# Seven block products for keys and values in the second layer's attention, and a rotation moved from GpSimd to ScalarE and VectorE

### What does this kernel compute?

```python
ql, kl, vl, ... = in_proj_split(h_l @ w_in)      # 256 tokens
qc, kc, vc, ... = in_proj_split(h_c @ w_in)      # 256 context tokens; qc unused in the last layer
def apply_rope(x, cos, sin):                     # only the first 256 tokens of q and k
    x1, x2 = x[..., :half], x[..., half:]
    return concatenate([x1 * c - x2 * s, x1 * s + x2 * c], axis=-1)
def diff_attend(q, k, v, lam):
    s = einsum('bqhcd,bkhcd->bchqk', q, k) * 64 ** -0.5
    p = softmax(s, axis=-1)
    return einsum('bhqk,bkhe->bqhe', p[:, 0] - lam * p[:, 1], v)
```

### What does the change do?

In the second layer, keys and values of heads 2 to 7 are made in pairs by seven products of four chunks each (42 products on 256 columns or the like); queries, which need only 256 tokens, stay plain (steps 8 and 9 of a pair, eight chunks each). GpSimd forms the weight sums of these six jobs and no longer takes part in the layer's rotation: ScalarE copies the four quarter blocks of 32 partitions to their places (`turned_halves`), and VectorE multiplies by the sine in `rope`. The copies are put behind the squares of the step before the head. The products have a fixed place in steps 2 to 13 (`part` 0 is behind the scores, 1 behind the turn, 2 behind the values), and gate pieces one in steps 13 to 15. A product waits for the copy or the addition before it in its bank.

```diff
+SEVEN_FILL = [{... as before ...},
+              {2: ("1q8 1q9", "1k1 1k2 1k6", "1k5 1k7 1k4 1k3"), 3: ("1v1 1v2", "1v6 1v5", "1v7"), 4: ("1v4 1v3", "2q8", ""),
+               5: ("2q9", "2k1 2k2", "2k6"), 6: ("2k5", "2k7", "2k4 2k3"), 7: ("2v1 2v2", "2v6", "2v5"),
+               8: ("2v7", "2v4 2v3", "3q8"), 9: ("3q9", "3k1", "3k2"), 10: ("3k6 3k5", "3k7", "3k4 3k3"),
+               11: ("3v1", "3v2", "3v6"), 12: ("3v5", "3v7", "3v4"), 13: ("3v3", "", "")}]
+GATE_FILL = {13: (0, 4, 0), 14: (3, 2, 0), 15: (3, 2, 0)}
...
         def paired(l, h):
-            return l == 0 and h >= 2
+            return h >= 2
...
 # GpSimd
-                    rotated(h)
+                    if l == 0:
+                        rotated(h)
...
 # ScalarE
+                def turned_halves(h):
+                    if paired(l, h):
+                        act.wait_ge(c_ad, adds_until(job_for(l, h, "k"), 2))
+                    act.wait_ge(roped, 8 * l + h)
+                    act.drain()
+                    for src, dst in ((32, 0), (0, 32), (96, 64), (64, 96)):
+                        last = copy(qkt[dst:dst + 32, :, :], qk_of(l, h)[src:src + 32, :, 0:S])
+                    last.then_inc(rot, 1)
...
                     if s >= 2:
                         squares_of(s - 2)
+                    if l and h < 7 and qt == 1:
+                        turned_halves(h + 1)
...
 # TensorE
                 def product_of(job, step):
                     t = SEVEN_JOBS[job][2]
+                    if step in (1, 6, 7, 4, 8, 9):
+                        pe.wait_ge(kept["att"], 6 * l + 6)
+                        if copies_until(job, step) > 1:
+                            pe.wait_ge(c_cp, copies_until(job, step) - 1)
+                    elif adds_until(job, step) > 1:
+                        pe.wait_ge(c_ad, adds_until(job, step) - 1)
+                    X, Y = PS[4][:, 0:S], PS[5][:, 0:S]
+                    if step in (8, 9):
+                        key = seven_keys(job)[step - 8]
+                        w = tile(key)
+                        for c in range(KC):
+                            last = mm(X, w[:, c, :], xnT[:, c, 0:nt], start=c == 0, stop=c == KC - 1)
+                        give(last, key)
+                        return
...
 # VectorE, rope(h)
+                    if h and l:
+                        V.tensor_tensor(qkt[:, :, :], qkt[:, :, :], cs(C_SIN), ALU.mult)
                     V.tensor_tensor(both[:, :, 0:S], both[:, :, 0:S], cs(C_COS), ALU.mult)
                     dve.drain()
-                    V.tensor_tensor(both[:, :, 0:S], both[:, :, 0:S], qkt[:, :, :], ALU.add).then_inc(roped, 1)
+                    V.tensor_tensor(both[:, :, 0:S], both[:, :, 0:S], qkt[:, :, :],
+                                    ALU.subtract if h and l else ALU.add).then_inc(roped, 1)
...
-                    if h < 7 and qt == nq - 1 and (l == 1 or h == 1):
-                        rope(h + 1)
                     seven_added(s, 1)
                     if s:
                         out_of(s - 1)
+                    if h < 7 and qt == nq - 1 and (l == 1 or h == 1):
+                        rope(h + 1)
```

More of the change, by code:

```diff
@@ L278 @@
         "BS": ((0, 2304, S),), "BV": ((0, 2560, S),)}
-SEVEN_JOBS = [(0, p, t) for p in (1, 2, 3) for t in "qkv"] + [(0, 0, "a"), (0, 0, "s")]
-SEVEN_FILL = {4: ("1q1 1q2", "1q6 1q5", "1q7"), 5: ("1q4 1q3", "1k1 1k2", "1k6"), 6: ("1k5", "1k7", "1k4 1k3"),
[7 rows of a table removed]
+SEVEN_JOBS = [(0, p, t) for p in (1, 2, 3) for t in "qkv"] + [(0, 0, "a"), (0, 0, "s")] + \
+    [(1, p, t) for p in (1, 2, 3) for t in "qkv"]
+SEVEN_FILL = [{4: ("1q1 1q2", "1q6 1q5", "1q7"), 5: ("1q4 1q3", "1k1 1k2", "1k6"), 6: ("1k5", "1k7", "1k4 1k3"),
[11 rows of a table added]
+GATE_FILL = {13: (0, 4, 0), 14: (3, 2, 0), 15: (3, 2, 0)}
 ROWS_AT = (8, 9, 10, 12, 13, 14, 16, 17, 18, 20, 21, 22, 24, 25, 26, 28)
@@ L299, in seven_keys, with seven_of, steps_until, copies_until @@
         pair = [("att", l, 2 * p + i, t) for i in range(2)]
-    return pair + [("sevensums", l, p, t, k) for k in range(2)]
-def seven_of(s, part):
-    return [(SEVEN_JOBS.index((0, int(x[0]), x[1])), int(x[2])) for x in SEVEN_FILL.get(s, ("",) * 3)[part].split()]
+    return pair if (l, t) == (1, "q") else pair + [("sevensums", l, p, t, k) for k in range(2)]
+def seven_of(l, s, part):
+    return [(SEVEN_JOBS.index((l, int(x[0]), x[1])), int(x[2])) for x in SEVEN_FILL[l].get(s, ("",) * 3)[part].split()]
+SEVEN_ORDER = [x for l in range(2) for s in sorted(SEVEN_FILL[l]) for part in range(3) for x in seven_of(l, s, part)]
+def steps_until(kinds, job, step):
+    return sum(x[1] in kinds for x in SEVEN_ORDER[:SEVEN_ORDER.index((job, step)) + 1])
+def copies_until(job, step):
+    return steps_until((1, 6, 7, 4, 8, 9), job, step)
+def adds_until(job, step):
+    return steps_until((2, 5, 3), job, step)
+def copies_of(l):
+    return sum(x[1] in (1, 6, 7, 4, 8, 9) for x in SEVEN_ORDER if SEVEN_JOBS[x[0]][0] <= l)
+def adds_of(l):
+    return sum(x[1] in (2, 5, 3) for x in SEVEN_ORDER if SEVEN_JOBS[x[0]][0] <= l)
 MIXER = ["A0q", "A0k"] + list(WIDE) + [f"A{_i}{_t}" for _i in (1, 2, 3) for _t in "qkv"]
@@ L426, in weight_tiles @@
                     col(("dt", l), wi, SSD_DT, 64)
-        for h in range(8 if l else 2):
+        for h in range(2):
             for n, t in enumerate("qkv"):
@@ L582, in build @@
         mT1, = carve(flat_of(mT), (KC, S))
-        t_all = [quarter(1024 * k, flat_of(mT)) for k in (1, 2, 3)] + [xnT[:, 0:4, S:T]]
-        t_first = [quarter(0, flat_of(mT)), quarter(0), t_all[0]]
+        t_all = [[quarter(1024 * k, flat_of(mT)) for k in (1, 2, 3)] + [xnT[:, 0:4, S:T]],
+                 [hT[:, 0:4, S:T], hT[:, 4:8, S:T], quarter(1024, flat_of(mT)), xnT[:, 0:4, S:T]]]
+        t_first = [quarter(0, flat_of(mT)), quarter(0), t_all[0][0]]
         beside_yz = [yz[:, 4 * i:4 * i + 4, S + P * m:S + P * m + P] for i in range(4) for m in range(2)]
@@ L744, in paired, with job_for @@
         def paired(l, h):
-            return l == 0 and h >= 2
-        def job_for(h, t):
-            return SEVEN_JOBS.index((0, h // 2, t))
+            return h >= 2
+        def job_for(l, h, t):
+            return SEVEN_JOBS.index((l, h // 2, t))
         def qk_of(l, h):
@@ L758, in seven_done @@
             if step in (1, 2, 7):
-                eng.wait_ge(c_pe, 3 * job + (1, 2, 7).index(step) + 1)
+                eng.wait_ge(c_pe, steps_until((1, 2, 7), job, step))
+            elif step in (8, 9):
+                made(eng, seven_keys(job)[step - 8])
             else:
@@ L925, in rotated @@
                     if paired(l, h):
-                        pool.wait_ge(c_cp, 4 * job_for(h, "k") + 4)
-                        pool.wait_ge(c_ad, 3 * job_for(h, "k") + 1)
+                        pool.wait_ge(c_cp, copies_until(job_for(l, h, "k"), 4))
+                        pool.wait_ge(c_ad, adds_until(job_for(l, h, "k"), 2))
                     else:
@@ L971, in _ @@
                 for h in range(1, 8):
-                    if l == 0 and h % 2 == 1 and h < 7:
+                    ahead = "" if h % 2 == 0 or h == 7 else "q" if l == 0 else "k" if h > 1 else ""
+                    for t in ahead:
                         pool.drain()
-                        sums_of_weights(seven_keys(job_for(h + 1, "q")), 4, c_ws)
+                        sums_of_weights(seven_keys(job_for(l, h + 1, t)), 4, c_ws)
                         pool.drain()
-                    rotated(h)
-                    if l == 0 and h % 2 == 1 and h < 7:
+                    if l == 0:
+                        rotated(h)
+                    if h % 2 == 1 and h < 7:
                         pool.drain()
-                        for t in "kv":
-                            sums_of_weights(seven_keys(job_for(h + 1, t)), 4, c_ws)
+                        for t in "v" if ahead == "k" else "kv":
+                            sums_of_weights(seven_keys(job_for(l, h + 1, t)), 4, c_ws)
                         pool.drain()
@@ L1375, in seven_copied @@
                 def seven_copied(s, part):
-                    for job, step in seven_of(s, part) if l == 0 else ():
-                        if step in (1, 6, 7, 4):
+                    for job, step in seven_of(l, s, part):
+                        if step in (1, 6, 7, 4, 8, 9):
                             seven_done(act, job, step)
-                            i, m = {1: (0, 0), 6: (0, 1), 7: (1, 1), 4: (1, 0)}[step]
+                            i, m = {1: (0, 0), 6: (0, 1), 7: (1, 1), 4: (1, 0), 8: (0, 0), 9: (1, 0)}[step]
                             scale = HD ** -0.5 if SEVEN_JOBS[job][2] == "q" else 1.0
@@ L1391, in _ @@
                           accum_out=cola[:, s % 4, 2 + c:3 + c]).then_inc(u_ex["att"], 1)
-                    direct = h < (7 if l else 1)
+                    direct = h < 1
                     if direct and l == 1 and qt == 1:
@@ L1420, in _ @@
                 for n in range(2 if l == 0 else 0):
```

(76 more changed lines are left out.)

### Where does the old version spend its time?

How to read it: one execution, slowest core, us unless ns; L and a number is a source line. 1 busy time by engine, 2 the same in 40 slices (tenths; PEclk the granted TensorE clock), 3 DMA queues, 4 the chain that set the end, 5 groups by cost and what they waited for, 6 DMA issues and landing times.

```text
span 2649.8 us, 39911 instructions
## 1 busy us (share of the span) xinstructions
PE 2608.3 (98%) x15266; PEld 2037.7 (77%) x15266; DVE 1568.6 (59%) x2636; ACT 786.9 (30%) x1812; POOL 1152.9 (44%) x918
## 2 busy tenths in 40 slices
PE   8999999999999999999999999999999999999998
PEld 7779994555555777888778888876666677899998
DVE  1437835777778577867859660126766733666253
ACT  2430103665656333200021210014555422201210
POOL 4018870333323545455415553401221222586885
PEclk9999999999999999999999999999999999999999
DMA  9437666434341223234455523264443322287653
GB/s 284 97 112 201 186 196 180 109 91 112 106 109 42 55 72 88 80 96 119 120 159 171 163 84 91 83 184 117 109 111 103 96 72 56 78 222 214 172 168 120
DMA packets 519310, 333.10 MB, mean 126 GB/s; under 512 B 15328, under 2 KB 485712, under 8 KB 518864
## 3 DMA queue, kind: packets, MB, share of 16 engines
q1 hardware_dynamic: 507888, 298.19, 40.0%
q0 software_dynamic: 10784, 31.46, 4.9%
q10 hardware_dynamic: 448, 0.89, 0.1%
HBM read 328.11 MB, written 2.38 MB: 125 GB/s over the span
## 4 chain that ended last, share of the span: by engine, by line
PE 88%; DVE 4%; issue 2%; ACT 2%; DVEq 1%; POOL 1%; PEld 1%; POOLq 0%; PEldq 0%; DMA 0%; ACTq 0%
PE ps L1859 43%; PE ps L1495 23%; PE ps L2216 3%; PE ps L2013 2%; PE ps L2038 2%; PE ps L2050 2%; PE ps L1990 1%; PE ps L2029 1%; PE ps L2155 1%; PE ps L2181 1%; PE ps L2213 1%; POOL TMP L932 1%; PE ps L1815 1%; PE ps L2320 1%; PE ps L1976 0%
## 5 line engine op out<-in xcount | busy, mean ns | idle before, releaser
L1495 PE MATMUL ps<-xnT,W 128*128 128x512 f32 (+1 forms) x1760 | 651.6, 526 | 1.8 <-DVE TMP L2793 0.8
L1495 PEld LDWEIGHTS ps<-xnT,W 128*128 128x128 f32 x1760 | 330.8, 190 | 290.0 <-issue 258.8
L1859 PE MATMUL ps<-TMP,W 128*128 128x128 f32 (+1 forms) x2848 | 482.3, 319 | 3.8 <-DVE TMP L2660 1.7
L899 POOL TENSOR_TENSOR W<-W 128x512 f32<-128x512 f32 x148 | 210.7, 1424 | 611.5 <-DMA W<-in_w_mlp 245.8
L1859 PEld LDWEIGHTS ps<-TMP,W 128*128 128x128 f32 x2848 | 422.9, 191 | 35.9 <-issue 3.9
L1859 PE MATMUL ps<-BIG,W 128*128 128x128 f32 (+1 forms) x2736 | 437.3, 314 | 0.5 <-DVE BIG L2672 0.3
L1859 PEld LDWEIGHTS ps<-BIG,W 128*128 128x128 f32 x2736 | 391.4, 191 | 27.6 <-issue 1.0
L1859 PE MATMUL ps<-xnT,W 128*128 128x128 f32 (+1 forms) x2032 | 324.2, 311 | 0.0
L1859 PEld LDWEIGHTS ps<-xnT,W 128*128 128x128 f32 x2032 | 288.7, 191 | 18.9 <-issue 0.6
L1007 ACT ACTIVATE TMP<-ps 128x512 f32<-128x512 f32 (+3 forms) x217 | 97.7, 457 | 624.8 <-PE ps L1859 399.6
L901 POOL TENSOR_TENSOR W<-W 128x512 f32<-128x512 f32 x148 | 211.0, 1426 | 25.6 <-issue 4.7
(11 more groups left out here) (388 smaller groups left out, 3317.7 us busy)
## 6 DMA issues: line engine op xcount, KB each, us to landing
W<-in_w_in SPq DMA_DIRECT2D x188, 512.0 KB, 4.3
W<-in_w_mlp SPq DMA_DIRECT2D x128, 512.0 KB, 4.0
W<-in_ada_w SPq DMA_DIRECT2D x96, 512.0 KB, 4.3
BIG<-cs_rows POOLq DMA_DIRECT2D x96, 256.0 KB, 4.8
W<-in_w_ssd_o SPq DMA_DIRECT2D x32, 512.0 KB, 4.6
W<-in_w_gate SPq DMA_DIRECT2D x22, 512.0 KB, 6.3
W<-in_w_up SPq DMA_DIRECT2D x22, 512.0 KB, 4.1
W<-in_w_down SPq DMA_DIRECT2D x16, 512.0 KB, 3.8
```

The source lines that it names most:

```text
L899: nc.gpsimd.tensor_tensor(w1[:, 0:K, :], wb[:, 0:K, :], wb[:, K:2 * K, :], ALU.add)
L1495: last = mm(dst, w[:, c, 0:m], rhs(k), start=k == 0, stop=k == total - 1)
L1859: done = mm(PS[bank][:, third + half * H:third + half * H + H], w[:, at + c, :], x[:, c, :], start=first and opens and c == 0, stop=last a ...
```

### What were the times without the change?

| | before |
|---|---|
| median of 3 runs | 2649.8 us (2647.96 to 2651.41) |
| the profiled execution | 2651.65 us, span 2649.8 us |
| TensorE busy | 2608.3 us (98%) |
| VectorE / ScalarE / GpSimd busy | 1568.6 / 786.9 / 1152.9 us |
| 2115 to 2310 us: TensorE busy | 193.13 of 195 us |
| the same stretch: VectorE / ScalarE / GpSimd busy | 78.44 / 49.95 / 59.36 us |

### What was predicted before the run?

TensorE was taken to bound the second layer's attention at full clock; 10 us saved against 12 to 13 us lost to waits, after credits for gate pieces and the last head, gave 2651.5 us, between 2644 and 2659 us.

### Faster or slower?

Run time stayed within half a per cent, up by 0.38%.

The kernel after takes 2660.81 us (median of 6 runs, 2657.35 to 2661.6) against 2648.94 us before (6 runs, 2647.64 to 2651.41). The ratio is 1.0038, 95% interval 1.0028 to 1.0049: slower by 0.4%. The span of the profiled execution is 2658.5 us.

What follows compares the result with a forecast made beforehand.

Steps and rivals of the forecast that it cites:

- rotation chain: Second layer, from the end of an odd step's scores: exponentials, copies, squares, quarter moves, VectorE operations, ending near 11.1 us.
- the low clock: Second layer's attention: TensorE taken at full clock from a 20 us mid-stage stretch; no loss to a lower clock counted.
- a gain in the last head: Step 13 and last head: gate pieces filled in and less waiting leave 12 to 13 us lost; no own figure.
- TensorE work saved by the products: Keys and values of three head pairs in the second layer: seven products each save some 10 us on TensorE.
- waits for the rotation, steps 3, 5, 7, 9, 11, 13: TensorE idle before the next head's scores: about 1, 1, 2.7, 2.7, 2 and 3.3 us, 12.7 us in all.
- products waiting for the one PSUM bank that ScalarE copies out: Back-to-back products in the one copied bank wait for ScalarE, about 2 us together.
- four moves: ScalarE's quarter moves after the squares: from 6.6 to near 8.8 us, as two copies of 512 columns took 1.08 us.

### Why was the prediction right or wrong?

The prediction was 2651.5 us, between 2644 and 2659 us, most likely within 0.2% of the kernel before; the measured change is from 2648.94 to 2660.81 us, 0.4% slower, an outcome to which it gave a chance of 0.27. The mechanism it named, scores that wait for a rotation chain longer than TensorE's work, was the right one and made most of the lost time. Its sum was too small by 10 us, two thirds of it in two terms: the low clock, which it put at nothing, and a gain in the last head, which had no figure and did not come.

"The stage" here is the second layer's attention from the scores of step 2 to the first gate matmul behind the last values. A step is one of the two tiles of asking tokens of a head; behind an odd step come the scores of the next head, which need its rotation.

The main cause is that the scores of heads 2 to 7 wait for a rotation that now ends a serial chain through ScalarE and VectorE, while the products leave TensorE less work to cover it: these waits are 14.7 of the 18.6 us in which TensorE is idle in the stage, against 1.9 us idle before and no wait for scores. With the rotation left out for these heads and all else kept, the kernel took 2642.76 us. With the seven products kept and the rotation back on GpSimd it took 2649.18 us; with the rotation moved and the products left plain, 2648.52 us. Each half of the change alone is level with the kernel before; together they cost 12 us. The products shorten TensorE's odd steps from about 12.1 us of work behind the scores to between 5.3 us (step 13: 6.33 us busy, less 1.06 us of scores) and 10.5 us (step 3, likewise), and the next scores start 8.8 to 11.6 us after the scores before them ended, as the rotation's chain allows.

Term by term, for the stage, with the predicted and the measured size:

| term | predicted | measured |
|---|---|---|
| TensorE work saved by the products | 10 us | 8.4 us |
| waits for the rotation, steps 3, 5, 7, 9, 11, 13 | 12.7 us (1, 1, 2.7, 2.7, 2, 3.3) | 14.7 us (1.0, 1.1, 2.8, 2.9, 2.0, 4.9) |
| products waiting for the one PSUM bank that ScalarE copies out | 2 us | 1.7 us |
| the last head and the gates | a gain without a figure; 3 us by the remainder | idle time outside the two rows above 2.2 us, against 1.9 us in all before: no gain |
| low clock | none | 3.5 us lost |

The measured column adds up: 14.7 + 1.7 + 3.5 + 0.3 us lost, less 8.4 us saved, is the 11.8 us by which the stage is longer.

- The step with the largest miss is the clock. The prediction read full clock off a stretch in which TensorE was busy for 20 of 20 us, and kept it for a stage into which it put 12.7 us of waits. After 2.86 us of idle time before step 10, and again after 4.9 us before step 14, the granted clock stood at 0.50 for a few microseconds; the two products of step 10 took 5.34 us, and 3.65 us with the rotation left out. Over the stage TensorE was busy 144.96 us, against 141.48 us for the same work without the rotation and its waits. With three heads turned a step earlier only one such stretch was left, behind 3.16 us of idle time, and the busy time was 143.30 us. So the low clock came with the waits, though not with every one of this length (below).
- The Trainium skill, page "TensorE: Matmul & The Clock Gate", section "HAM oscillation — how this bites in real kernels", describes a wait between bursts of matmuls that puts the clock back, so that the next burst starts at the lower level. The trace shows this behind 2.86, 3.16 and 4.9 us of idle time, but not behind 2.80 and 2.95 us.
- The second step that failed is the credit for the last head. In its words, "gate pieces filled into step 13 and less waiting in the last head" are what brought 14.7 us lost down to "12 to 13", and by the forecast itself (2651.5 us, 1.7 us above the 2649.8 us known then) down to 11.7 us. No row stood behind it. TensorE was idle for 1.9 us in the whole stage before, so less waiting could give no more than that, and the last head came out with as much idle time as before.
- The waits for the rotation were sized well in steps 3, 5, 7, 9 and 11, though four moves took 2.54 us and not the 2.2 us taken from copies out of PSUM. In step 13 the wait was 4.9 us, not 3.3: TensorE's work, gate pieces included, was 5.3 us (4.8 in the sum), but the rotation ended some 10.2 us after the scores and not 8.1, since the sine and cosine products took 1.62 and 1.75 us instead of 0.69 us each, while GpSimd made weight sums for the merge.
- The Trainium skill, page "SBUF — State Buffer", section "Who interferes with whom", says that a VectorE `tensor_tensor` with both inputs in SBUF contends with GpSimd's reads. The trace agrees: 1.62 and 1.75 us beside the sums, 0.69 and 0.68 us in step 9, where GpSimd was idle.
- The work saved was 8.4 us, not 10: a product takes 1.73 us only inside a run, and up to 1.98 us behind a break. That breaks account for all of the missing 1.6 us was not shown. The prediction's own terms (14.1 and 14.3 us for a pair's keys and values, 12.2 and 12.5 us for their products) give 11.1 us for three pairs; it took 10 without saying why. Its 14.1 us is not four times the 3.63 us it quotes for half a head's keys (14.5 us), but four times the 3.53 us from one start to the next.
- Taken together: 1.6 us less saved, 2.0 us more waiting before scores, 3.5 us of low clock and about 3 us of credit that did not come, less 0.3 us at the bank, make the 10 us.

What stays open: with the products kept and GpSimd turning the heads, 8 us of saved work still gave no time, since 9.3 us of idle time took its place. The profile of that run names 4.1 us before scores, 2.2 us for turned probabilities, 2.4 us for the bank and the last values. Whether another order of the three engines would keep the 8 us was not tried.

### What carries over to other kernels?

Work taken off the bottleneck engine is only won where that engine was the last to be ready. Lay the shortened step beside the longest serial chain of the other engines in the same step, and count the difference as idle time: it is a minimum, since engines can slow each other (0.69 to 1.75 us for one VectorE operation here) and TensorE's granted clock can fall behind a long wait (3.5 us lost here). Two changes that are each free can be dear together, one using up the slack that the other relies on; and every term of the sum needs a row, the credits above all.

### What was not expected of the hardware?

- The granted clock fell to 0.50 after an idle stretch of 2.86 us before step 10, but not after one of 2.80 us before step 8 in the same trace, nor after one of 2.95 us in the run with GpSimd turning the heads (1.00 in the 6 us behind it). Nothing here tells which idle stretch brings it on.
- ScalarE's copy of 32 partitions by 512 elements inside SBUF took 0.63 us, while one of 128 partitions by 512 elements out of PSUM took 0.60 us: a quarter of the data in as much time.
- A VectorE operation on one column took 1.07 us instead of 0.22 us in step 13, beside GpSimd's sums, so short ones are stretched too. This one did not delay the rotation: VectorE waited 0.40 us for ScalarE's moves afterwards.
